# Modulation, norm and epilogue issued between the matmul groups of the FFN

**Profiler page.** How to read it: one execution, slowest core, us unless ns; L and a number is a source line. 1 busy time by engine, 2 the same in 40 slices (tenths; PEclk the granted TensorE clock), 3 DMA queues, 4 the chain that set the end, 5 groups by cost and what they waited for, 6 DMA issues and landing times.

```text
span 9368.7 us, 93572 instructions; the slowest of 8 cores (9316.4 to 9368.7 us)
## 1 busy us (share of the span) xinstructions
PE 6746.7 (72%) x31226; PEld 3115.5 (33%) x31796; DVE 2611.3 (28%) x4636; ACT 2473.9 (26%) x4102; POOL 571.6 (6%) x634
## 2 busy tenths in 40 slices
PE   3999355988875679597449869487945676766977
PEld 1334222333332335243124424243512222222534
DVE  3230355244322131422312232213142111113123
ACT  1222311000002222312322231222143555553131
POOL 0000000000000111000011100011100000000110
PEclk9979577999987789798669879788966777877988
DMA  5213201555542645200065432454600000001644
GB/s 73 87 67 127 71 12 24 166 166 157 163 130 49 73 46 56 22 9 1 9 79 57 44 31 21 54 58 40 60 12 13 10 9 9 8 13 20 61 39 76
DMA packets 852456, 520.18 MB, mean 56 GB/s; under 512 B 618999, under 2 KB 785711, under 8 KB 851891
## 3 DMA queue, kind: packets, MB, share of 16 engines
q0 software_dynamic: 687968, 218.01, 22.3%
q1 hardware_dynamic: 153076, 257.73, 9.0%
q10 hardware_dynamic: 10944, 38.41, 1.0%
HBM read 683.13 MB, written 48.89 MB: 78 GB/s over the span
## 4 chain that ended last, share of the span: by engine, by line
PE 60%; DVE 16%; ACT 8%; DMA 7%; issue 7%; SPq 1%; DVEq 0%; ACTq 0%; POOL 0%; another core or an unknown queue 0%; POOLq 0%
PE ps L373 59%; ACT arena L383 7%; DVE arena L386 7%; DVE arena L395 6%; DMA arena<-w_mod 3%; DMA arena<-c_dftI 1%; DVE arena L392 1%; SPq L128 1%; DVE arena L402 1%; ACT arena L400 1%; DMA arena<-c_dftF 1%; DMA y<-arena 1%; DVEq L94 0%; DMA arena<-xs 0%; ACT L383 0%
## 5 line engine op out<-in xcount | busy, mean ns | idle before, releaser
L373 PE MATMUL ps<-arena 128*128 128x512 bf16 (+5 forms) x30353 | 6586.1, 370 | 2241.2 <-ACT arena L383 1400.4
L373 PEld LDWEIGHTS ps<-arena 128*128 128x128 bf16 (+2 forms) x30923 | 2991.2, 103 | 5824.1 <-issue 3407.3
L383 ACT ACTIVATE arena<-ps,arena 128x512 bf16<-128x512 f32 (+6 forms) x1250 | 812.2, 654 | 1816.2 <-PE ps L373 1463.2
L383 ACT ACTIVATE arena<-arena 128x512 bf16<-128x512 f32 (+8 forms) x1405 | 817.8, 607 | 1272.0 <-DVE arena L386 940.9
L386 DVE TENSOR_TENSOR arena<-ps,arena 128x512 f32<-128x512 f32 (+6 forms) x768 | 466.6, 622 | 2211.5 <-PE ps L373 1483.1
L386 DVE TENSOR_TENSOR arena<-arena,ps 128x512 bf16<-128x512 f32 (+3 forms) x808 | 487.5, 603 | 2080.8 <-PE ps L373 2054.6
L395 DVE SCALAR_TENSOR_TENSOR arena<-arena 128x512 f32<-128x512 f32 (+2 forms) x1008 | 670.5, 680 | 889.1 <-ACT arena L383 843.9
L383 ACT ACTIVATE arena<-ps 128x512 f32<-128x512 f32 (+2 forms) x760 | 398.7, 526 | 1573.6 <-PE ps L373 1386.4
L400 ACT COPY arena<-ps 128x512 f32<-128x512 f32 (+1 forms) x468 | 258.5, 552 | 2048.0 <-PE ps L580 1219.4
L386 DVE TENSOR_TENSOR arena<-arena 128x512 f32<-128x512 f32 (+7 forms) x919 | 543.7, 592 | 235.7 <-ACT arena L383 141.9
L128 POOL DMA_DIRECT2D arena<-ffn_w_gate x176 | 154.1, 876 | 1750.9 <-PE ps L373 1538.5
(11 more groups left out here) (49 smaller groups left out, 521.7 us busy)
## 6 DMA issues: line engine op xcount, KB each, us to landing
arena<-c_dftF SPq DMA_DIRECT2D x96, 1024.0 KB, 6.2
arena<-c_dftI SPq DMA_DIRECT2D x512, 128.0 KB, 2.4
arena<-w_mod POOLq DMA_DIRECT2D x64, 768.0 KB, 14.0
arena<-ffn_w_gate POOLq DMA_DIRECT2D x176, 256.0 KB, 4.3
arena<-ffn_w_up POOLq DMA_DIRECT2D x176, 256.0 KB, 5.4
arena<-ffn_w_down POOLq DMA_DIRECT2D x128, 352.0 KB, 5.4
arena<-htab SPq DMA_DIRECT2D x80, 512.0 KB, 5.1
htab<-arena ACTq DMA_DIRECT2D x36, 1024.0 KB, 9.0
```

The lines of the kernel that those rows point to most:

```text
L373: self.S.op("pe", lambda e: e.matmul(out, lhsT, rhs, start=start, stop=stop), reads=reads, writes=[ps])
L383: self.S.op("act", lambda e: e.activation(out=out, in_=in_, func=func, **kw), reads=reads, writes=writes)
```

**Timings so far.**

| what | value |
|---|---|
| the two timed runs | 9376.96 us, 10177.0 us (median 9776.98) |
| the profiled execution's own time | 9370.28 us |
| its span on the slowest core | 9368.7 us (the 8 cores: 9316.4 to 9368.7) |
| mean granted TensorE clock | 0.83 on every core |
| busy | PE 6746.7 us (72%), DVE 2611.3 (28%), ACT 2473.9 (26%), POOL 571.6 (6%) |
| chain that ended last | PE 60%, DVE 16%, ACT 8%, DMA 7%, issue 7% |

**Reference program.**

```python
def modulation(cond, w, b):            # w: 1024 x 6144 for each layer
    m = jax.nn.silu(cond) @ w + b
    m = m.reshape(m.shape[0], 1, 6, D_MODEL)
    return tuple(m[:, :, k] for k in range(6))

def swiglu(h, wg, wu, wd):             # 1024 -> 2816 -> 1024
    return (jax.nn.silu(h @ wg) * (h @ wu)) @ wd

for i in range(DEPTH):
    sh1, sc1, g1, sh2, sc2, g2 = modulation(cond, P['w_mod'][i], P['b_mod'][i])
    ...
    x = x + g1 * rms_norm(h, gn[1])
    h = rms_norm(x, gn[2]) * (1 + sc2) + sh2
    h = swiglu(h, P['ffn_w_gate'][i], P['ffn_w_up'][i], P['ffn_w_down'][i])
    x = x + g2 * rms_norm(h, gn[3])
```

**Change tried.** The modulation of the next layer, the norm of the second super-tile and the epilogue of the first become Python generators, and the FFN calls `next` on them between its matmul groups. The modulation (48 steps, each one load of 128 columns into a ring of two slots and 8 small matmuls; before, 16 loads of 384 columns into a ring of three) gives five steps after each gate/up step of the first half of the first super-tile. The norm of the second super-tile gives two steps after each sub-tile of the second down phase. The epilogue of the first gives one after each sub-tile of the second super-tile's first gate/up phase. The first norm and the last epilogue stay as they were.

```diff
-            if i + 1 < depth:
-                self.modulation(i + 1)
-            self.ffn(i)
+            self.ffn(i, embed_mod=(i + 1 if i + 1 < depth else None))
...
+    def norm_mod_gen(self, i, ka, t0, n, col, dst, doff):
+        lt = self.lt[i]
+        xT = self.xT
+        self.stats([xT[:, c, t0:t0 + n] for c in range(NCH)], [xT] * NCH, n, D)
+        yield
+        for c in range(NCH):
+            tf = self.next_tf()
+            self.stt(tf[:, 0:n], xT[:, c, t0:t0 + n], lt[:, ka, c, col:col + 1], self.rstd[:, 0:n], ALU.mult, ALU.mult,
+                     [xT, lt, self.rstd], [tf])
+            self.act(dst[:, c, doff:doff + n], tf[:, 0:n], AF.Identity, [tf, lt], [dst],
+                     bias=lt[:, ka + 1, c, col:col + 1])
+            yield
+
+    def epilogue_gen(self, i, kg, yb, yoff, t0, n, col):
+        lt = self.lt[i]
+        xT = self.xT
+        self.stats([yb[:, c, yoff:yoff + n] for c in range(NCH)], [yb] * NCH, n, D)
+        yield
+        for c in range(NCH):
+            tf = self.next_tf()
+            self.stt(tf[:, 0:n], yb[:, c, yoff:yoff + n], lt[:, kg, c, col:col + 1], self.rstd[:, 0:n], ALU.mult,
+                     ALU.mult, [yb, lt, self.rstd], [tf])
+            self.tt(xT[:, c, t0:t0 + n], xT[:, c, t0:t0 + n], tf[:, 0:n], ALU.add, [xT, tf], [xT])
+            yield
...
+    def modulation_gen(self, i, ring):
+        S = self.S
+        ps = self.ps[7]
+        wsrc = self.dr["w_mod"][i].rearrange("(kc p) n -> p kc n", p=128)
+        for fc in range(48):
+            slot, view = self.wload(ring, wsrc[:, :, fc * 128:(fc + 1) * 128], 8, 128)
+            for kc in range(8):
+                self.mm(ps, ps[:, fc * 2:fc * 2 + 2], view[:, kc, :], self.scT[:, kc, :], kc == 0, kc == 7,
+                        [slot, self.scT])
+            yield
+        self.modulation_finish(i, ps)
+        yield
...
+            mring = Ring(self, "mring", 2, 8 * 128)
+            modg = self.modulation_gen(embed_mod, mring)
...
-            for (t0, n, col) in subs:
-                self.norm_mod(i, 3, t0, n, col, hTs, t0 - s0)
+        for (t0, n, col) in subs0:
+            self.drain(self.norm_mod_gen(i, 3, t0, n, col, hTs, t0 - s0_), 100)
+        for sti, (s0, subs) in enumerate(FFN_ST):
+            nxt = FFN_ST[sti + 1] if sti + 1 < len(FFN_ST) else None
+            pend_norm = None
...
                         self.tt(hid[:, hl, lo:lo + n], tf[:, 0:n], pu[:, 0:n], ALU.mult, [tf, pu], [hid])
+                        if pend_epi is not None:
+                            self.drain(pend_epi, 1)
+                    if sti == 0 and half == 0 and modg is not None:
+                        self.drain(modg, 5)
+                if pend_epi is not None:
+                    self.drain(pend_epi, 1000)
+                    pend_epi = None
+                if half == 1 and nxt is not None:
+                    ns0, nsubs = nxt
+                    pend_norm = self.chain([self.norm_mod_gen(i, 3, t0, n, col, hTs, t0 - ns0)
+                                            for (t0, n, col) in nsubs])
...
+                        if pend_norm is not None:
+                            self.drain(pend_norm, 2)
...
-            for (t0, n, col) in subs:
-                self.epilogue(i, 5, yb, t0 - s0, t0, n, col)
+            pend_epi = self.chain([self.epilogue_gen(i, 5, yb[0], t0 - s0, t0, n, col) for (t0, n, col) in subs])
+            if nxt is None:
+                self.drain(pend_epi, 1000)
+                pend_epi = None
```

More of the change, by code:

```diff
@@ L546, in modulation, with modulation_finish @@
                             kc == 0, kc == 7, [slot, self.scT])
+        self.modulation_finish(i, ps)
+        S.barrier()
+        A.release(mk)
+    def modulation_finish(self, i, ps):
         r0, _ = self.vidx["bmod%d" % i]
@@ L565, in modulation @@
             self.tt(lt[:, 5, :, col], m(5), g3, ALU.mult, rd, [lt])
-        S.barrier()
-        A.release(mk)
     def load_xT(self):
@@ L664, in outproj, with drain, chain, ffn @@
         A.release(mk)
-    def ffn(self, i):
+    @staticmethod
+    def drain(gen, k=1):
+        if gen is None:
+            return
+        for _ in range(k):
+            try:
+                next(gen)
+            except StopIteration:
+                return
+    def norm_mod_gen(self, i, ka, t0, n, col, dst, doff):
[21 more added lines that the diff above has]
+            yield
+    def chain(self, gens):
+        for g in gens:
+            yield from g
+    def modulation_gen(self, i, ring):
[8 more added lines that the diff above has]
+            yield
+        self.modulation_finish(i, ps)
+        yield
+    def ffn(self, i, embed_mod=None):
         S, A = self.S, self.A
@@ L670, in ffn @@
         hid = A.alloc("hid", [11, 1280], BF16)
-        yb = A.alloc("ybf", [NCH, 1280], F32)
+        yb = [A.alloc("ybf", [NCH, 1280], F32)]
         ring = Ring(self, "fring", 3, 16 * 128)
+        modg = None
+        if embed_mod is not None:
+            mring = Ring(self, "mring", 2, 8 * 128)
+            modg = self.modulation_gen(embed_mod, mring)
         wg = self.dr["ffn_w_gate"][i].rearrange("(kc p) n -> p kc n", p=128)
@@ L676, in ffn @@
         kk = 0
-        for (s0, subs) in FFN_ST:
-            for (t0, n, col) in subs:
-                self.norm_mod(i, 3, t0, n, col, hTs, t0 - s0)
+        pend_epi = None
+        s0_, subs0 = FFN_ST[0]
+        for (t0, n, col) in subs0:
[3 more added lines that the diff above has]
+            pend_norm = None
             for half in range(2):
@@ L712, in ffn @@
                         if half == 0:
-                            self.copy("act", yb[:, oc, lo:lo + n], ps[:, 0:n], [ps], [yb])
+                            self.copy("act", yb[0][:, oc, lo:lo + n], ps[:, 0:n], [ps], [yb[0]])
                         else:
-                            self.tt(yb[:, oc, lo:lo + n], yb[:, oc, lo:lo + n], ps[:, 0:n], ALU.add, [yb, ps], [yb])
-            for (t0, n, col) in subs:
-                self.epilogue(i, 5, yb, t0 - s0, t0, n, col)
+                            self.tt(yb[0][:, oc, lo:lo + n], yb[0][:, oc, lo:lo + n], ps[:, 0:n], ALU.add,
+                                    [yb[0], ps], [yb[0]])
+                        if pend_norm is not None:
+                            self.drain(pend_norm, 2)
+                if pend_norm is not None:
+                    self.drain(pend_norm, 1000)
+                    pend_norm = None
+            if pend_epi is not None:
+                self.drain(pend_epi, 1000)
+            pend_epi = self.chain([self.epilogue_gen(i, 5, yb[0], t0 - s0, t0, n, col) for (t0, n, col) in subs])
+            if nxt is None:
+                self.drain(pend_epi, 1000)
+                pend_epi = None
+        if modg is not None:
+            self.drain(modg, 1000)
         S.barrier()
```

**After the run.** Run time went up by 0.75%.

| what | before | after |
|---|---|---|
| executions used for the ratio | 9364.12, 9365.74, 9376.96 us | 9437.81 to 9441.65 us |
| ratio after / before | | 1.0075, 95% interval 1.0056 to 1.0095 |
| profiled execution | 9370.28 us | 9453.95 us |
| spans of the 8 cores | 9316.4 to 9368.7 us | 9405.0 to 9452.4 us |
| median span of cores 0 to 3 | 9353.9 us | 9419.4 us |

What follows compares the result with a forecast made beforehand. TensorE was taken to bound the FFN while its weights arrive; mixed-in modulation loads would end prefetch. 9377 - 160 (norm and epilogue) + 225 (three modulations) = 9442 us; predicted 9440 us, 9290 to 9620 us in 8 of 10 cases.

Steps and rivals of the forecast that it cites:

- the mechanism: GpSimd's queue in gate/up steps: third modulation load waits for a slot, fifth for the third, next gate/up loads behind; no prefetch.
- the base of the sum: Whole kernel: the time before the change, 9377 us, from which 160 us was subtracted and to which 225 us was added.
- The gain: Between the super-tiles of four FFNs: 40 of 80 us saved in each, 160 us.
- the loss: Three modulations moved into gate/up steps: 168 us each against 93 removed, 75 more each, 225 us.
- The modulation in the stream: Gate/up steps with modulation loads: 17.5 us lost in each of 9.6 steps, 168 us per modulation.
- slow restart: After each step's wait for loads: matmuls restart at half clock, some 3 us more.
- Norm and epilogue in the stream: Between super-tiles: sums of squares enter the stream, six at some 5 us, 40 us left of 80 per FFN.
- The strongest way to a faster time: Steps end at 19.7 us DMA limit without clock loss, interleaved sums cost 20 us: 9180 us; faster by over 2%: 0.07.

**Why the forecast was right about the mechanism, and which step of it failed.**

**The step that failed is the base of the sum, 9377 us.** The forecast was 9377 - 160 + 225 = 9442 us, slightly slower, with a range of 9290 to 9620 us. The two timed executions of the kernel before had taken 9376.96 and 10177.0 us. The forecast started from the lower one and put the 800 us between them at nothing, without a reason, in the sum and in the range. Over all executions the changed kernel has a median of 9839.62 us, 400 us above the forecast and outside the range: four of its eleven executions took 9437.81 to 9441.65 us and the other seven 9561.39 to 10245.55 us. The kernel before behaves the same: three of ten at 9364.12 to 9376.96 us, seven at 9841.37 to 10214.26 us. What makes an execution take the longer time no run here shows.

Against the executions that its base stands for, the forecast holds: 9437.81 to 9441.65 us, ratio 1.0075 to the 9364.12 to 9376.96 before. The mechanism stood, but that the number fits so well is partly luck. The gain was put at 160 us and is some 195, the loss at 225 and is some 257; the two misses, 35 and 32 us, cancel.

**The main cause of the slowdown: the modulation's loads broke the prefetch of the FFN's weights.** GpSimd issues all weight loads in program order. With five modulation loads per gate/up step and two slots, the third waits for small matmuls that stand behind the step's big ones in TensorE's queue, the fifth for the third's landing and its small matmuls, and the next gate/up loads stand behind the fifth. A step went from 8.65 us to 26.7 us. The three phases that hold a modulation grew by 532 us together, where three stages of some 275 us in all were removed. Shown: with ten slots in place of two and nothing else changed, the first of these phases fell from 276 to 145 us and the kernel by 392 us; with one load per step instead of five, still two slots, it fell to 101 us and the kernel by 490 us; with the modulation alone put back as a separate stage the kernel fell by 256 us.

**The modulation in the stream, put at 168 us each, took 177 us.** The forecast had a step at 26.2 us: the 8.65 us of its matmuls, 5 us for the third load and 9 us for the next three (14.5 us idle), 3 us of slow restart. Measured: 5.35 + 1.08 + 4.16 + 3.59 = 14.2 us idle, and 11.5 to 12 us for the row of matmuls, 16 small ones among them. The restart is the granted clock, 0.50 right after the wait (1.2 GHz of 2.4), then back to full: 2.3 us in the step that was looked at, so some 22 of the 177. The Trainium skill, page "TensorE: Matmul & The Clock Gate", section "HAM oscillation — how this bites in real kernels", tells the same of DMA waits between bursts: each burst then starts at half rate. The trace agrees, with the 0.50 above.

**Norm and epilogue in the stream gained 195 us, put at 160.** They were counted at 40 us left of 80 in each FFN; the stretch with both in it, the first super-tile's second down phase and the second's first gate/up phase, went from 228 to about 180 us, so some 32 are left. The sum of squares does make TensorE follow ScalarE, as said. All told it costs 5.3 us apiece (32 / 6), of which 2 are idle time (12 us for the six). The estimate had also counted that the matmuls behind it slow down; the granted clock stays at 0.95 around it. Shown alone: with only this part of the change the first four cores took 9163 us against 9354 before.

**The strongest way to a faster time had a wrong floor.** It was 19.7 us a step, from a DMA share of 0.65 for two loads per 8.65 us, read as if 1.00 were the limit. With ten slots the later steps took 14.4 to 17.9 us at a share of 1.39 and 125 GB/s; with 1.39 as the limit the same working gives 14.2 us. The separate modulation stage had shown 1.05 at 136 GB/s already, which no limit of 1.00 allows; the forecast used that very number and did not draw the conclusion. It did no harm to the sum, since the loads waited for slots and not for bandwidth.

**What to carry to other kernels.**

When loads of one stream are mixed into another on the same issuing queue, write down for every load which matmul frees its slot: if that one stands behind work of the same step, every load behind it in the queue loses its prefetch. Interleave a few loads per step (no more than there are slots, freed a step earlier) and over as many steps as there are. Here one per step instead of five was worth 490 us, and left some 14 us of a modulation's cost where a separate stage held some 92. Elementwise work of another engine can go into a matmul stream at the price of its reductions, 5 us each here, against the 13 us (80 / 6) that each took between the super-tiles. And where two timed executions of one kernel are 800 us apart, a forecast has to say which of them it is for.

**What the runs showed of the hardware that was not expected.**

- The DMA share of the profile does not end at 1.00. For loads in rows of 256 bytes it goes with the bytes: 0.65 at 62 GB/s, 0.72 at 69, 1.39 at 125. For the rows of 768 bytes of the separate modulation stage it was 1.20 at 153 GB/s in the middle of the stage. The highest found were about 1.4 and 1.2 for the two; the room that is left is counted from there and not from 1.00.
- Rows of 256 bytes in SBUF moved less than rows of 768. The mean of 136 GB/s over the separate stage of the kernel before has the wait for its first load and its end in it; in the middle it moved 153 GB/s (first line, kernel before), where the ten-slot kernel (second line) moved 125, or 18% less:

```profile
3020.00:3095.00 75.00, 10.12 (x312) 9.40 (x312) 0.00 (x0) 0.00 (x0) 11.36 (x13) 0.50 1.20 153
...
3106.00:3170.00 64.00, 47.26 (x353) 25.31 (x354) 7.18 (x12) 6.31 (x12) 19.46 (x22) 0.82 1.39 125
```

  The Trainium skill, page "DMA: Bandwidth & Descriptors", section "Why small descriptors are slow (HBM only)", puts an overhead of 27% on descriptors of 256 bytes; here the whole difference is the 18% above, with other things differing too, so no run isolates it.
- With two slots a modulation load lands in 5.4 us (median), with ten in 19.8 us, and the kernel with ten is the faster one: time to landing says little when the queue is full by design.
